# Squares added on VectorE, and forget logits from the loaded x in fp32 in four column groups, in a two-layer decoder trunk

**Profiler page.** One profiled execution on the slowest core, in us unless ns is written; L12 is line 12 of the kernel. 1 busy time (PEld: TensorE's weight loads), 2 busy tenths in 40 slices (PEclk: granted clock), 3 DMA queues, 4 the chain that ended last, 5 costly groups with the idle time before them and its releaser, 6 DMA issues.

```text
span 408.6 us, 4927 instructions; the slowest of 8 cores (405.1 to 408.6 us)
## 1 busy us (share of the span) xinstructions
PE 392.0 (96%) x1918; PEld 267.4 (65%) x1918; DVE 221.0 (54%) x271; ACT 213.4 (52%) x279; POOL 43.8 (11%) x42
## 2 busy tenths in 40 slices
PE   8999999989999998999999999999999999999993
PEld 8878878868787665778888888766444434444332
DVE  2993756646554449699988988796310120000004
ACT  5952337565666667897778776792321131211202
POOL 2532000311121100000000000016413000000000
PEclk9999999999999998999999999999999989999997
DMA  8999998970432688699999999999999999999940
GB/s 204 338 332 348 331 324 286 300 246 23 151 134 106 216 257 284 209 318 292 318 314 318 341 343 340 347 331 338 344 338 333 349 347 331 349 346 337 334 160 26
DMA packets 19513, 115.26 MB, mean 282 GB/s; under 512 B 2578, under 2 KB 2979, under 8 KB 6436
## 3 DMA queue, kind: packets, MB, share of 16 engines
q1 hardware_dynamic: 18752, 113.84, 83.4%
q10 hardware_dynamic: 740, 1.12, 1.0%
HBM read 114.70 MB, written 0.26 MB: 281 GB/s over the span
## 4 chain that ended last, share of the span: by engine, by line
PE 78%; DVE 11%; ACT 6%; issue 2%; DMA 1%; ACTq 1%; SPq 0%; DVEq 0%
PE bank L1207 14%; PE bank L1209 14%; PE bank L1208 14%; PE bank L1516 14%; PE bank L1527 8%; DVE wl L853 4%; PE bank L1537 4%; ACT high L562 2%; PE bank L1347 2%; DMA raw<-w_pieces 1%; DVE xl L892 1%; PE bank L1338 1%; DVE wl L841 1%; PE bank L1593 1%; PE bank L1576 1%
## 5 line engine op out<-in xcount | busy, mean ns | idle before, releaser
L853 DVE TENSOR_TENSOR wl<-raw,high 128x2048 fp32r<-128x2048 f32 x22 | 51.8, 2363 | 10.0 <-ACT high L562 10.0
L562 ACT ACTIVATE high<-raw 128x2048 fp32r<-128x2048 f32 x22 | 42.2, 1918 | 4.4 <-PE bank L1209 4.4
L1516 PE MATMUL bank<-raw,h_own 128*64 128x512 f32 x168 | 40.8, 618 | 1.2 <-DVE h_own L886 1.2
L1208 PE MATMUL bank<-high,hT 128*128 128x512 f32 x92 | 36.7, 399 | 0.0
L1209 PE MATMUL bank<-high,hT 128*128 128x512 f32 x92 | 36.6, 398 | 0.0
L1207 PE MATMUL bank<-wl,hT 128*128 128x512 f32 x80 | 33.4, 418 | 2.0 <-DVE wl L853 1.6
L853 DVE TENSOR_TENSOR wl<-raw,wh 128x2048 fp32r<-128x2048 f32 x13 | 29.6, 2290 | 5.4 <-ACT wh L562 5.4
L1160 DVE TENSOR_TENSOR aT<-bank,sg 128x128 f32<-128x128 f32 x11 | 3.2, 292 | 46.8 <-ACT sg L815 46.8
L1207 PE MATMUL bank<-xl,kh 128*128 128x512 f32 x64 | 26.4, 413 | 1.5 <-DVE wl L859 1.5
L562 ACT ACTIVATE wh<-raw 128x2048 fp32r<-128x2048 f32 x13 | 24.8, 1914 | 4.6 <-PE bank L1209 2.6
L1146 DVE TENSOR_TENSOR xT<-xT,bank 128x256 f32<-128x256 f32 x4 | 1.7, 421 | 45.4 <-PE bank L1593 45.4
(11 more groups left out here) (251 smaller groups left out, 790.4 us busy)
## 6 DMA issues: line engine op xcount, KB each, us to landing
raw<-w_in SPq DMA_DIRECT2D x30, 1024.0 KB, 13.3
raw<-w_out SPq DMA_DIRECT2D x14, 1024.0 KB, 17.3
raw_high<-w_in SPq DMA_DIRECT2D x8, 1024.0 KB, 14.2
raw<-w_sv SPq DMA_DIRECT2D x6, 1024.0 KB, 8.2
raw<-w_so SPq DMA_DIRECT2D x6, 1024.0 KB, 13.3
raw<-w_su SPq DMA_DIRECT2D x5, 1024.0 KB, 11.3
raw<-w_q SPq DMA_DIRECT2D x4, 1024.0 KB, 19.5
raw<-w_k SPq DMA_DIRECT2D x4, 1024.0 KB, 27.4
```

Of the source, the lines that this page charges most:

```text
L562: nc.scalar.activation(hi_of(n), raw_of(n), ACT.Copy).then_inc(w_hi, 1)
L853: nc.vector.tensor_tensor(lo_of(n), raw_of(n), hi_of(n).bitcast(F32), ALU.subtract).then_inc(w_lo, 1)
L1208: nc.tensor.matmul(out_, a[0], b[0], start=False, stop=False)
L1516: ins = nc.tensor.matmul(bank[b][side(kk % 2), :], h_own[:, kk, :], piece(raw_of(n), k), start=kk < 2, stop=kk >= KD - 2)
```

**Starting point.**

| what | value |
|---|---|
| time, median of 3 runs | 412.35 us |
| profiled execution: own time / span of its slowest core (core 5) | 410.57 us / 408.6 us |
| spans of the 8 cores | 405.1 to 408.6 us |
| PE busy over the span | 392.0 us (96%) |
| DVE, ACT, POOL busy | 221.0, 213.4, 43.8 us |
| PE share of the chain of waits | 78% |
| granted TensorE clock, 0 to 120 us | 1.00 in every stretch |
| PE busy in 17 to 30 us (13 us) | 12.28 us |
| PE busy in 30 to 75 us (45 us) | 45.00 us |
| DVE subtraction of 128x2048, `wl` from `raw` and `wh` | 2290 ns mean |
| PE's sum over the squares (reads `sq`) | starts at 36.05 us |
| DVE's last `wl` before that (items 2 and 3, two in 4.49 us) | starts at 26.59 us |

**Computes.**

```python
def rms_norm(x, w):
    return x * rsqrt(mean(x * x, axis=-1) + NORM_EPS) * w

h = rms_norm(x, mixer_norm_w[0])
q, k, v, f_logit = split(h @ w_in, [1024, 2048, 3072], axis=-1)     # f_logit: 512 x 16
c = cumsum(log_sigmoid(f_logit + b_f), axis=tokens)                 # per head
s = einsum('bhqd,bhkd->bhqk', q, k) * scale + c[..., :, None] - c[:, :, None, :]
o = softmax(causal(s)) @ v
```

**Change tried.** DVE adds the squares, after the low part of item 2. The forget weights are scaled by the norm's gain and kept in fp32, padded from 16 to 32 columns. Amid V's second item, ahead of its last feature block, PE multiplies them with the loaded fp32 `x_in`: feature block kk goes to column group kk % 4 of bank 6 (32 rows each). ACT copies the bank to `f_raw`, and after item 3 one fp32 product with `sel` (which adds rows 16 of each group) sums the groups. The weights' load moves from SyncE's queue to ACT's, right behind the norms.

```diff
@@ -49,7 +49,6 @@
 NORM_EPS = 1e-6
 LN_EPS = 1e-5
 MASKED = 3.0e38
-LOW = 64
 C_LOW = 32
 
 
@@ -241,7 +240,8 @@
         fz = at("fz", [H, T], F32, work)
         cT = at("cT", [H, T], F32, work + 8 * T)
         wf = at("wf", [P, KD, H], F32, work + 12 * T)
-        wfs = at("wfs", [P, KD, LOW + H], F32R, work + 24 * T)
+        wfs = at("wfs", [P, KD, C_LOW], F32, work + 16 * T)
+        f_raw = at("f_raw", [P, T], F32, work + 24 * T)
         k_hc = place("k_hc", [P, 2, T], F32R)
         mask = place("mask", [P, T])
         fa = at("fa", [H, T], F32, top[0])
@@ -325,8 +325,8 @@
         spread, rms_ready = sem("spread"), sem("rms_ready")
 
         v_act, v_dve = sem("v_act"), sem("v_dve")
-        wf_hi, wf_lo, f_done, f_read, fz_done, fe_done = (sem(n) for n in ("wf_hi", "wf_lo", "f_done", "f_read",
-                                                                             "fz_done", "fe_done"))
+        wf_scaled, f_grouped, f_copied, f_done, f_read, fz_done, fe_done = (sem(n) for n in (
+            "wf_scaled", "f_grouped", "f_copied", "f_done", "f_read", "fz_done", "fe_done"))
         c_ready, c_hi, c_lo = sem("c_ready"), sem("c_hi"), sem("c_lo")
         q_done, q_turned, q_hi, q_lo = sem("q_done"), sem("q_turned"), sem("q_hi"), sem("q_lo")
         heads_chosen, q_again = sem("heads_chosen"), sem("q_again")
@@ -449,7 +449,6 @@
                 item_piece(k // PIECES, k % PIECES)
             for n in LOADS[2:]:
                 if n == 4:
-                    sp.dma_start(wf[:, :, :], w_forget).then_inc(wf_loaded, 16)
                     sp.dma_start(bf[:, :], b_forget).then_inc(bf_loaded, 16)
                 elif n == 5:
                     sp.dma_start(mask[:, :], causal).then_inc(mask_loaded, 16)
@@ -470,18 +469,11 @@
             pool.wait_ge(zeroed, step.n)
             nc.gpsimd.affine_select(out=ident[:, :], in_=ident[:, :], compare_op=ALU.not_equal, fill=1.0, base=0,
                                     pattern=[[-1, P]], channel_multiplier=1).then_inc(consts, 1)
-            step.inc(nc.gpsimd.memset(wfs[:, :, :].bitcast(F32), 0.0))
+            step.inc(nc.gpsimd.memset(wfs[:, :, :], 0.0))
             step.inc(nc.gpsimd.memset(k_hc[:, :, :].bitcast(F32), 0.0))
 
 
-            for n in range(1, 4):
-                pool.wait_ge(sq_done, n + 1)
-                ge(pool, sq_added, n - 1)
-                nc.gpsimd.tensor_tensor(sq[:, 0:2, :], sq[:, 0:2, :], sq[:, 2 * n:2 * n + 2, :], ALU.add)\
-                    .then_inc(sq_added, 1)
-            pool.wait_ge(sq_added, 3)
-            nc.gpsimd.tensor_tensor(sq[:, 0, :], sq[:, 0, :], sq[:, 1, :], ALU.add).then_inc(sq_added, 1)
-
+            pool.wait_ge(zeroed, step.n)
             pool.wait_ge(summed, 1)
             pool.wait_ge(folds, 5)
             for a in range(2):
@@ -578,6 +570,7 @@
                 nc.scalar.activation(dst, src, ACT.Sqrt).then_inc(root_done, 1)
 
             act.dma_start(nw[:, :, :], norms).then_inc(nw_loaded, 16)
+            act.dma_start(wf[:, :, :], w_forget).then_inc(wf_loaded, 16)
 
             act.wait_ge(consts, 3)
             nc.scalar.activation(cols[:, 3, 0:1], bias[:, 0:1], ACT.Copy)
@@ -592,10 +585,9 @@
                 if k % 2 == 1:
                     nc.scalar.activation(sq[:, k - 1:k + 1, :], x_in[:, k - 1:k + 1, :], ACT.Square).then_inc(sq_done, 1)
             hi(2)
+            act.wait_ge(f_grouped, 1)
+            nc.scalar.activation(f_raw[:, :], bank[6][:, :], ACT.Copy).then_inc(f_copied, 1)
             hi(3)
-            act.wait_ge(wf_loaded, 16)
-            act.wait_ge(zeroed, 2)
-            nc.scalar.activation(wfs[:, :, 0:H], wf[:, :, :], ACT.Copy).then_inc(wf_hi, 1)
             root(1, TT, cols[:, 1, 0:TT], cols[:, 0, 0:TT])
             hi(4)
 
@@ -893,6 +885,10 @@
                                                in1=xh[:, k, :].bitcast(F32), op0=ALU.mult, op1=ALU.subtract)\
                     .then_inc(xl_done, 1)
                 lo_piece(k // PIECES, k % PIECES)
+                if k == 3:
+                    dve.wait_ge(wf_loaded, 16)
+                    dve.wait_ge(zeroed, 2)
+                    weighed(wfs[:, :, 0:H], wf[:, :, :], N_ATT, 0, KD, H).then_inc(wf_scaled, 1)
             dve.wait_ge(consts, 4)
             nc.vector.tensor_tensor(fold[:, :], ident[:, 0:OWN], ident[:, OWN:P], ALU.add).then_inc(folds, 1)
             nc.vector.tensor_copy(dup[:, :, :], ident[:, OWN:P].unsqueeze(1).broadcast_to([P, 2, OWN])).then_inc(folds, 1)
@@ -903,10 +899,14 @@
                 nc.vector.tensor_tensor(sel[:, :], sel[:, :].bitcast(F32), ident[:, first:first + H], ALU.add)\
                     .then_inc(folds, 1)
             lo(2)
+            for n in range(1, 4):
+                dve.wait_ge(sq_done, n + 1)
+                ge(dve, sq_added, n - 1)
+                nc.vector.tensor_tensor(sq[:, 0:2, :], sq[:, 0:2, :], sq[:, 2 * n:2 * n + 2, :], ALU.add)\
+                    .then_inc(sq_added, 1)
+            dve.wait_ge(sq_added, 3)
+            nc.vector.tensor_tensor(sq[:, 0, :], sq[:, 0, :], sq[:, 1, :], ALU.add).then_inc(sq_added, 1)
             lo(3)
-            dve.wait_ge(wf_hi, 1)
-            nc.vector.tensor_tensor(wfs[:, :, LOW:LOW + H], wf[:, :, :], wfs[:, :, 0:H].bitcast(F32), ALU.subtract)\
-                .then_inc(wf_lo, 1)
             dve.wait_ge(summed, 1)
             nc.vector.tensor_copy(ss[:, 0:TT], bank[7][:, 0:TT]).then_inc(sums_read, 1)
             dve.wait_ge(sums_read, 1)
@@ -930,10 +930,7 @@
             dve.wait_ge(rms_ready, 1)
             dve.wait_ge(bf_loaded, 16)
             nc.vector.tensor_tensor(fz[:, :], bank[0][0:H, :], rms_row[0:H, :], ALU.mult).then_inc(f_read, 1)
-            nc.vector.tensor_tensor(fa[:, :], bank[0][LOW:LOW + H, :], rms_row[LOW:LOW + H, :], ALU.mult)\
-                .then_inc(f_read, 1)
-            dve.wait_ge(f_read, 2)
-            chained(nc.vector.tensor_tensor(fz[:, :], fz[:, :], fa[:, :], ALU.add))
+            dve.wait_ge(f_read, 1)
             chained(nc.vector.tensor_scalar(fz[:, :], fz[:, :], bf[:, 0:1], None, ALU.add))
             nc.vector.scalar_tensor_tensor(out=fa[:, :], in0=fz[:, :], scalar=-1.0, in1=fz[:, :], op0=ALU.mult,
                                            op1=ALU.max).then_inc(fz_done, 1)
@@ -1237,6 +1234,13 @@
             used(ins)
             for k in range(4):
                 pe.wait_ge(xl_done, PIECES + k + 1)
+                if k == 3:
+
+                    pe.wait_ge(wf_scaled, 1)
+                    for kk in range(KD):
+                        g = slice(kk % 4 * C_LOW, (kk % 4 + 1) * C_LOW)
+                        f_ins = nc.tensor.matmul(bank[6][g, :], wfs[:, kk, :], x_in[:, kk, :], start=kk < 4, stop=kk >= 4)
+                    f_ins.then_inc(f_grouped, 1)
                 ready_piece(1, k)
                 for t in range(TT):
                     ins = values_product(0, 1, k, t)
@@ -1246,6 +1250,7 @@
             for t in range(TT - 1):
                 if t == TT - 2:
 
+                    pe.wait_ge(f_copied, 1)
                     pe.wait_ge(consts, 4)
                     pe.wait_ge(sq_added, 4)
                     for u in range(TT):
@@ -1267,11 +1272,8 @@
 
             pe.wait_ge(v_act, 2)
             pe.wait_ge(v_dve, 2)
-            pe.wait_ge(wf_lo, 1)
-            for k in range(KD):
-                nc.tensor.matmul(bank[0][0:LOW + H, :], wfs[:, k, :], xl[:, k, :], start=k == 0, stop=False)
-                ins = nc.tensor.matmul(bank[0][0:LOW + H, :], wfs[:, k, :], xh[:, k, :], start=False, stop=k == KD - 1)
-            ins.then_inc(f_done, 1)
+            pe.wait_ge(folds, 5)
+            nc.tensor.matmul(bank[0][0:H, :], sel[:, :].bitcast(F32), f_raw[:, :], start=True, stop=True).then_inc(f_done, 1)
             pe.wait_ge(r_done, 1)
             for t in range(TT):
                 ins = nc.tensor.matmul(bank[1][:, t * P:(t + 1) * P], r_all[:, t:t + 1].broadcast_to([P, P]),
@@ -1297,7 +1299,7 @@
                     pe.wait_ge(w_lo, lo_count(n, p % 2))
 
                     if p == 0:
-                        pe.wait_ge(f_read, 2)
+                        pe.wait_ge(f_read, 1)
                     elif p == 1:
                         pe.wait_ge(rms_ready, 1)
                     else:
```

**Estimate beforehand.** PE was taken to bound the stretch from 30 to 75 us: -0.9 - 3.7 + 1.9 + 0.95 = -1.75 us, nearly all reaching the end, less a little. Forecast 410.8 us, 8 times in 10 between 409.7 and 411.9 us.

**Outcome.** The edit hardly moved the run time (-0.22%).

| | before | after |
|---|---|---|
| median over 22 runs each | 413.44 us | 412.55 us |
| ratio of the times | | 0.9978 (95%: 0.9969 to 0.9987) |
| profiled execution, own time / span of its slowest core (core 5) | 410.57 / 408.6 us | 412.86 / 410.8 us |
| PE, DVE, POOL busy | 392.0, 221.0, 43.8 us | 391.2, 217.1, 33.4 us |
| last product on TensorE to the end of the span, 8 cores | 5.3 to 5.6 us | 6.2 to 7.5 us |

The change makes the kernel 0.9 us (0.22%) faster. In some runs the cores of one die show a granted clock of 0.92 instead of 0.99 and the time is 425 us or more; the medians hold them, the ratio leaves them out. The two profiled executions can't be compared by their spans: that of before was the fastest execution of before on record, that of after an ordinary one. They are compared by stretches.

The account below looks back on a forecast made before the run.

Parts of the forecast that it names:

- The wait for item 1 goes: PE's one wait between 30 and 75 us, for item 1's last low pieces, was to vanish, removing 0.9 us.
- VectorE can carry the squares: The four adds of squares were to cost DVE 4.1 us, about what it gets back, causing no new wait.
- Four column groups run side by side: Eight fp32 forget products on PE in four column groups were to take two rounds, adding 1.9 us.
- the strongest way to a slower kernel: The four groups run one after another, 7.6 us instead of 1.9, giving 416.3 us; slower by over 0.2%: chance 0.08.
- Forget logits by one product instead of sixteen: On PE, dropping the 16 forget products was to remove 3.7 us and the summing product to add 0.95 us.
- All of TensorE's terms together: PE's removed and added work was to sum to -1.75 us.
- Nearly all of it should reach the end: PE stays on the path to the scores and the later weight stream shifts along, so nearly all 1.75 us was to survive.
- The full granted clock in the stretch of the change: PE was taken to be busy at full granted clock from 30 to 75 us, where the change acts.

**Why the prediction was wrong in its size.**

It said 410.8 us (409.7 to 411.9), faster. The direction and the work on TensorE were right; the time lies outside. The measured effect is 0.9 us (0.9978, 0.9969 to 0.9987) where 1.55 us was forecast (410.8 against the three early runs' 412.35 us). The other 1.1 us of the miss is that before itself, over 22 runs, takes 413.44 us and not 412.35 us: two of the three early runs were the lowest of the 22. Either part alone would have left the time inside the range (412.35 - 0.9 = 411.45 us; 413.44 - 1.55 = 411.89 us, barely).

The main cause of the smaller gain: up to the end of the attention TensorE was 1.8 us earlier, as forecast, but storing the output became 1.1 us longer (3.7 instead of 2.6 us in the median of the cores), because a fetch of VectorE's instructions now falls into the store.

**The wait for item 1 goes (forecast 0.9 us): right.** VectorE's low pieces of 128x512 took up to 2.90 us while GpSimd added squares, and 0.69 us without. TensorE no longer waits there.

**VectorE can carry the squares (forecast 4.1 us): right.** Three adds took 3.88 us and the last 0.69 us, ending at 30.4 us; the sum was wanted at 36.9 us.

**Four column groups run side by side (forecast 1.9 us for eight fp32 products): right.** They took 1.86 us, where eight products one after another at 0.95 us would be 7.6 us, a factor of 4.1. The Trainium skill, "TensorE: Matmul & The Clock Gate", section "Why this matters for your kernels", gives 2.38 times for three tiles of 32 columns; this trace shows the full gain for four in fp32. That the groups run one after another, the strongest way to a slower kernel, did not come about.

**Forget logits by one product instead of sixteen (forecast 3.7 us out, 0.95 us in): right.** 3.68 us became 0.96 us. All of TensorE's terms together, 1.75 us, were measured behind the forget product as 1.81 us on the slowest core and 1.86 us in the median of the cores, and 1.76 us was still there when the attention's output is turned, at 158 us.

**"Nearly all of it should reach the end": this step failed.** TensorE's lead was forecast as 1.75 us, but a term of +1.1 us was missing behind its last product. Storing the output, from the first issue to the end of the span, took 2.58 to 2.78 us on all forty cores of five profiles of the kernel before (two of them of a form that loads only half of some late weights), and 3.43 to 4.72 us on all forty of five such profiles of the kernel after. In each of those forty, and in none of the others, an 8 KB packet of instructions is fetched during the store. On every one of the forty the last eight packets of 1 KB of the store start within 0.01 us of its end (on core 5 of the first profile at 409.33 us). Mostly it took 0.3 to 0.8 us; the four cores on which it took 1.6 to 1.8 us have the four longest stretches, 4.4 to 4.7 us. The change had made VectorE's instruction stream 5 rows longer (316 instead of 311; a row is an instruction that the trace lists). Its earlier packet came at row 185 to 187 in both kernels; the next came at row 315, which the kernel before, with 311 rows, never reached. With 32 small copies added where VectorE was idle, the packet came near 329 us instead, the store was back at 2.61 to 2.68 us on all eight cores, and the kernel measured 0.9965 of before (0.9944 to 0.9986) instead of 0.9978; the intervals overlap, so the timed runs agree with the trace and add little to it. 1.75 - 1.1 = 0.65 us, near the measured 0.9 us (0.5 to 1.3 us by its interval).

The Trainium skill, "Runtime: NRT & Kernel Launch", section "Instruction fetch mechanics", says that each engine fetches its next block of instructions with its own DMA queue, 256 instructions in 16 KiB, and that the cost of crossing into the next block is mostly hidden. The profile agrees that it is a DMA. Queue q8 of the kernel after has 15 packets of 16 KB, as the page says; those of q14 are 8 KB. VectorE's come 128 or 129 rows apart in the kernel after and 132 to 134 with the 32 copies added. By that page's block 8 KB would be 128 instructions, an estimate. Here the cost was not hidden: the last packets of the store waited for it.

**The full granted clock in the stretch of the change: right.** It was 1.00 on every core of the kernel after too, from 0 to 120 us, so the clock there does not explain the miss. In another set of executions, in which the granted clock was 0.92 to 0.94 on all cores, the change made no measurable difference (1.0012, 0.9994 to 1.0029); in one profile of each kernel there, 0.3 us of the lead was left when the attention's output is turned, and the end was again longer (3.4 to 3.8 us from the first issue of the store instead of 2.6 us). Why the lead was smaller there is not shown.

Not settled: how much of TensorE's lead the stream of weights takes in single executions. The last stage of both kernels was 0 to 4.5 us longer than its shortest 19.65 us where the last weights came late, depending on core and execution. With 11 MB less traffic both were 1.5 to 1.7 us faster, in two or three executions of each, too few to tell the two kernels apart in this. Against an ordinary profile of before, of 412.44 us, the profiled kernel after starts its last product 1.5 us earlier (medians of the cores), so much of the lead seems to last until there; over single cores the difference goes from -1.3 to 3.6 us.

**What to carry to other kernels.**

A gain on the busiest engine has to be followed to the last byte of output: compare the stretch from the last product to the end in both traces, not only the stage that was changed. An unchanged tail that got longer on every core is worth a look at the DMA traffic in it, and instruction packets there are named in the list of queues. A few instructions more on one engine moved such a packet into the final store here, and 32 more moved it out again.

**What the hardware showed that was not expected.**

- A packet of instructions in the final store of 256 KB made it 0.8 to 2.1 us longer (2.6 us to between 3.4 and 4.7 us), although the packet itself took 0.3 to 1.8 us; on each of 40 cores only the last eight of 256 packets of 1 KB waited for it.
- VectorE's 128x512 subtraction took 2.90 us instead of 0.69 us while GpSimd added two tiles of squares (2.97 us for the add): four times as long.
- Eight fp32 products of 32 columns in four column groups cost 1.86 us, no more than two single ones (0.95 us each); the distance between starts was 0.33 us instead of 0.23 us at the change from fp32r to fp32 and at the change back.
- The same kernel on the same chip took 425.0 us in one set of executions, with a granted clock of 0.92 to 0.94 on all eight cores, and 412.44 and 412.52 us in two executions of a later set, with 0.985 or more.
